# A two-layer trunk on Trainium2: VectorE sums a tile's squares, one matmul takes the mean, the pooling groups run by falling width, and the attention gate has two buffers

## The edit

For each tile VectorE adds the eight blocks of squares, seven additions of 128x512 with the running sum in float32 and the last result in bfloat16, and TensorE does one matmul on the sum. The squares of the second tile are taken in the last two groups of the first tile instead of the first three. The pooling groups run with windows 16, 8, 4, 2 instead of 2, 4, 8, 16; the weights and scales are put in the same order on the host. The bfloat16 copies of x for PLE's gate (`act_copy`) are issued block by block: for tiles 2 and 3 between the gates of the tile before. G alternates between `gb` and a second buffer, which lies in the last block of `y1` at first and in the weight slots later, so that G of step n waits for the readers of step n-2. In the takes the last matmul for a mean, its additions and the last normalized blocks change places, and the first logits of the attention wait for 14 takes instead of 16.

```diff
 SB_SCALE = 64 ** -0.5
-POOL_W = (2, 4, 8, 16)
+GROUPS = (3, 2, 1, 0)
+POOL_W = (16, 8, 4, 2)
 HALO = 16
...
+G_MOVE = (NC_ - 2) * NS + 10
 OUT0 = ((0, 1), (2, 3), (4,), (5, 6, 7))
+NSQ = NC_ - 1
...
     sqb = [sb(f"sqb{i}", [128, TT], BF16, a0) for i in range(2)]
+    sqs = sb("sqs", [128, TT], BF16, a0)
     fixt = sb("fixt", [128, 16], F32, a0)
...
     xc = sb("xc", [128, NC_, TT], BF16, [at_wsl])
+    gb_y = sb("gb_y", [128, 2, TT], F32, [at_y7])
+    gb_w = sb("gb_w", [128, 2, TT], F32, [at_wsl])
     kq0 = [KT2[0], QT2[0]]
+    def gbuf(n):
+        if n % 2 == 0:
+            return gb
+        return gb_y if n < G_MOVE else gb_w
...
         e.wait_ge(d_cst, 16)
-        for c in range(NC_):
-            pe_rms(e, 0, c, 7)
+        pe_rms(e, 0, 7)
         for tt in range(NTT):
...
                     pe_front(e, tt, g + 1)
-                if g < 2 and tt + 1 < NTT:
-                    pe_rms(e, tt + 1, 4 * g, 7)
-                    pe_rms(e, tt + 1, 4 * g + 1, 7)
                 pe_group(e, tt, g)
...
                     pe_out0(e, tt - 1, OUT0[g][0])
-                if g < 2 and tt + 1 < NTT:
-                    pe_rms(e, tt + 1, 4 * g + 2, 7)
-                    pe_rms(e, tt + 1, 4 * g + 3, 7)
                 if tt > 0:
...
                         pe_out0(e, tt - 1, n)
+                if g == (3 if tt == 0 else 2) and tt + 1 < NTT:
+                    pe_rms(e, tt + 1, 7)
         for n in range(NC_):
...
                 pe_ple(e, 0, tt, n)
-                if tt >= 1:
-                    pe_rms(e, NTT + tt - 1, n, 7)
+            if tt >= 1:
+                pe_rms(e, NTT + tt - 1, 7)
...
                 pe_stat(e, t - 1)
-            if t < 4:
-                pe_rms(e, 2 * NTT - 1, 2 * t, 4)
-                pe_rms(e, 2 * NTT - 1, 2 * t + 1, 4)
-        e.wait_ge(v_f, 16)
+            if t == 3:
+                pe_rms(e, 2 * NTT - 1, 4)
+        e.wait_ge(v_f, 14)
         pe_qk(e, 0, 0)
...
-    def pe_rms(e, k, c, bank):
-        if c == 0 and k >= 1:
+    def pe_rms(e, k, bank):
+        if k >= 1:
             e.wait_ge(a_ln, k)
-        if c == 0 and k == 2 * NTT - 1:
+        if k == 2 * NTT - 1:
             e.wait_ge(v_tm, 30)
-        e.wait_ge(a_sq, NC_ * k + c + 1)
-        e.matmul(ps[:, bank, :], ond, sqb[c % 2][:], start=(c == 0), stop=(c == NC_ - 1)).then_inc(p_sq, 1)
+        e.wait_ge(v_sq, NSQ * (k + 1))
+        e.matmul(ps[:, bank, :], ond, sqs[:], start=True, stop=True).then_inc(p_sq, 1)
...
             e.wait_ge(a_g, n)
+        else:
+            e.wait_ge(v_f, 16)
         for h in range(2):
...
                 act_front(e, tt, g)
-                if more and g < 3:
-                    for c in ((0, 1), (2, 3, 4, 5), (6, 7))[g]:
+                for c in ((), (), (0, 1, 2, 3), (4, 5, 6, 7))[g] if tt == 0 else ((0, 1), (2, 3, 4, 5), (6, 7), ())[g]:
+                    if more:
                         act_sq(e, tt + 1, c)
-                if more and g == 2:
+                if more and g == (3 if tt == 0 else 2):
                     act_rstd(e, tt + 1, 7)
-        act_copy(e, 0, 0)
-        act_copy(e, 0, 1)
+        for tt in (0, 1):
+            for c in range(NC_):
+                act_copy(e, 0, tt, c)
         for tt in range(NTT):
...
                 act_sg(e, 0, tt, n)
+                if 1 <= tt < NTT - 1:
+                    act_copy(e, 0, tt + 1, n)
             if tt >= 1:
                 act_rstd(e, NTT + tt - 1, 7)
-            if tt + 2 < NTT:
-                act_copy(e, 0, tt + 2)
...
                 act_sq(e, 2 * NTT - 1, 2 * a + 1)
-            if a == 3:
+            if a == 4:
                 act_rstd(e, 2 * NTT - 1, 4)
...
                 act_pass2(e, t)
-        act_copy(e, 1, 0)
-        act_copy(e, 1, 1)
+        for tt in (0, 1):
+            for c in range(NC_):
+                act_copy(e, 1, tt, c)
         for tt in range(NTT):
...
                 act_sg(e, 1, tt, n)
-            if tt + 2 < NTT:
-                act_copy(e, 1, tt + 2)
+                if 1 <= tt < NTT - 1:
+                    act_copy(e, 1, tt + 1, n)
...
             e.wait_ge(g_xadd, NC_ * tt + c + 1)
-        if NC_ * k + c >= 2:
-            e.wait_ge(p_sq, NC_ * k + c - 1)
+        if c >= 2:
+            e.wait_ge(v_sq, NSQ * k + max(1, c - 2))
+        elif k >= 1:
+            e.wait_ge(v_sq, NSQ * (k - 1) + 6 + c)
         e.activation(out=sqb[c % 2][:], in_=xap(c, tt), func=AF.Square).then_inc(a_sq, 1)
     def act_rstd(e, k, bank):
-        e.wait_ge(p_sq, NC_ * (k + 1))
+        e.wait_ge(p_sq, k + 1)
         if 2 <= k < 2 * NTT - 2:
...
-    def act_copy(e, layer, tt):
-        if tt >= 2:
+    def act_copy(e, layer, tt, c):
+        if c > 0:
+            pass
+        elif tt >= 2:
             e.wait_ge(p_ple, 64 * layer + 16 * (tt - 1))
...
             e.wait_ge(p_qk, 2 * NT)
-        for c in range(NC_):
-            if layer == 0:
-                e.wait_ge(v_om, om_at['o', tt, c] + 1)
-            else:
-                e.wait_ge(v_o1, NC_ * tt + c + 1)
-            e.activation(out=PL[layer]['x1b'][tt % 2][c], in_=xap(c, tt), func=AF.Copy).then_inc(a_x1b, 1)
+            e.wait_ge(v_ae, NT)
+        if layer == 0:
+            e.wait_ge(v_om, om_at['o', tt, c] + 1)
+        else:
+            e.wait_ge(v_o1, NC_ * tt + c + 1)
+        e.activation(out=PL[layer]['x1b'][tt % 2][c], in_=xap(c, tt), func=AF.Copy).then_inc(a_x1b, 1)
...
         e.wait_ge(p_cum, n + 1)
-        if n >= 1:
-            e.wait_ge(v_as, n)
-            e.wait_ge(v_ae, n)
-        e.activation(out=gb[:, :, lo:TT], in_=ps[:, 2:4, lo:TT], func=AF.Exp, scale=-1.0).then_inc(a_g, 1)
+        if n >= 2:
+            e.wait_ge(v_as, n - 1)
+            e.wait_ge(v_ae, n - 1)
+        if n == 1:
+            e.wait_ge(g_xadd, 32)
+        if n == G_MOVE + 1:
+            e.wait_ge(p_f, ready(NC_ - 1, 'q'))
+        e.activation(out=gbuf(n)[:, :, lo:TT], in_=ps[:, 2:4, lo:TT], func=AF.Exp, scale=-1.0).then_inc(a_g, 1)
...
         e = nc.vector
+        for i in range(NSQ):
+            dve_sq(e, 0, i)
         for c in range(NC_):
...
             for g in range(4):
+                if tt + 1 < NTT:
+                    for i in ((), (), (0, 1, 2), (3, 4, 5, 6))[g] if tt == 0 else ((0,), (1, 2, 3, 4), (5, 6), ())[g]:
+                        dve_sq(e, tt + 1, i)
                 if g + 1 < 4:
...
                 dve_tm(e, 0, tt, n)
+                if tt >= 1 and n >= 1:
+                    dve_sq(e, NTT + tt - 1, n - 1)
                 if tt >= 2:
...
         for t in range(16):
-            if t == 3:
-                for c in range(NC_):
-                    dve_xh1(e, 3, c)
+            for i in ((0,), (1, 2), (3, 4), (5, 6))[t] if t < 4 else ():
+                dve_sq(e, 2 * NTT - 1, i)
+            if 4 <= t < 8:
+                dve_xh1(e, 3, 2 * t - 8)
+                dve_xh1(e, 3, 2 * t - 7)
             if t not in act_at:
...
+    def dve_sq(e, k, i):
+        e.wait_ge(a_sq, NC_ * k + i + 2)
+        if i == 0:
+            if 2 <= k < 2 * NTT - 2:
+                e.wait_ge(v_xh, NC_ * (k - 1))
+            elif k >= 2 * NTT - 2:
+                e.wait_ge(p_uz, 64)
+            e.tensor_tensor(rstd[k], sqb[0][:], sqb[1][:], ALU.add).then_inc(v_sq, 1)
+            return
+        e.wait_ge(v_sq, NSQ * k + i)
+        if i == NSQ - 1 and k >= 1:
+            e.wait_ge(p_sq, k)
+        e.tensor_tensor(sqs[:] if i == NSQ - 1 else rstd[k], rstd[k], sqb[(i + 1) % 2][:], ALU.add).then_inc(v_sq, 1)
     def dve_xh0(e, tt, c):
...
                 e.wait_ge(g_xadd, 32)
+            if c == NC_ - 1:
+                e.wait_ge(v_ae, G_MOVE)
             e.tensor_tensor(y1[:, c, cols], ps[:, b, :], lnv[a % 2][:], ALU.mult).then_inc(v_f, 1)
...
             e.wait_ge(p_avs, n)
-        e.scalar_tensor_tensor(ab[1][:, :, lo:TT], E1[n % 2][:, :, lo:TT], -1.0, gb[:, :, lo:TT], ALU.add, ALU.mult).then_inc(v_as, 1)
+        e.scalar_tensor_tensor(ab[1][:, :, lo:TT], E1[n % 2][:, :, lo:TT], -1.0, gbuf(n)[:, :, lo:TT], ALU.add, ALU.mult).then_inc(v_as, 1)
...
             e.wait_ge(p_ave, n)
-        e.tensor_tensor(ab[0][:, :, lo:TT], E0[n % 3][:, :, lo:TT], gb[:, :, lo:TT], ALU.mult).then_inc(v_ae, 1)
+        e.tensor_tensor(ab[0][:, :, lo:TT], E0[n % 3][:, :, lo:TT], gbuf(n)[:, :, lo:TT], ALU.mult).then_inc(v_ae, 1)
```

More of the change, by code:

```diff
@@ L184, in build_program @@
     Vt2 = [sb(f"Vt{i}", [128, 16, 128], BF16, a1) for i in range(2)]
+    at_y7 = a1[0] + (NC_ - 1) * S * 2
     y1 = sb("y1", [128, NC_, S], BF16, a1)
@@ L225, in build_program @@
     g_init = sem("g_init")
-    a_sq, p_sq = sem("a_sq"), sem("p_sq")
+    a_sq, v_sq, p_sq = sem("a_sq"), sem("v_sq"), sem("p_sq")
     a_ln, a_rstd = sem("a_ln"), sem("a_rstd")
@@ L1084, in prep_inputs @@
     vecs[:, V_ANORM:V_ANORM + 8] = col(a_norm[0])
-    vecs[:, V_ASCALE:V_ASCALE + 8] = col(a_scale[0])
+    vecs[:, V_ASCALE:V_ASCALE + 8] = col(f(a_scale[0]).reshape(4, 256)[GROUPS, :].reshape(D))
     vecs[:, V_KVN:V_KVN + 8] = col(kv_norm)
```

(6 more changed lines are left out.)

## What the kernel has to compute

```python
def rms_norm(x, g):
    xf = x.astype(jnp.float32)
    y = xf * lax.rsqrt(jnp.mean(xf * xf, axis=-1, keepdims=True) + EPS)
    return (y * g.astype(jnp.float32)).astype(x.dtype)
# pool_mixer: u, z = split(h @ w_in); in 4 groups of 256 channels, trailing means over
# 2/4/8/16 positions minus u itself give pooled; mixed = pooled @ w_group * scale
#     return (mixed * jax.nn.silu(z)) @ w_out
# stick_breaking_attention, per head, s < t:
#     log_keep = jax.nn.log_sigmoid(-logits)
#     later = lax.cumsum(log_keep, reverse=True) - log_keep
#     a = jnp.exp(jax.nn.log_sigmoid(logits) + later);  out = a @ v
# each layer:
#     x = x + mixer(rms_norm(x))
#     x = x + (p[i] @ ple_w[i]) * jax.nn.sigmoid(x @ ple_gate_w[i])
```

## Where the time went without the edit

| what | before |
|---|---|
| time, median of 3 runs | 1253.85 us (lowest 1253.05) |
| the profiled execution's own time | 1258.81 us |
| its span on the slowest core (core 5) | 1257.8 us |
| busy over the span: TensorE, VectorE, ScalarE | 1098.7, 938.0, 883.6 us |
| 0 to 80 us (start, first tile): TensorE, VectorE, ScalarE busy | 44.89, 35.49, 25.35 us |
| 160 to 210 us (mixer): TensorE, VectorE, ScalarE busy of 50 | 44.32, 36.61, 13.52 us |
| 300 to 420 us (PLE of layer 0, takes, first steps): TensorE busy of 120 | 101.02 us (33.02 + 34.96 + 33.04), granted clock 0.80, 0.79, 0.76 |
| 600 to 800 us (attention): TensorE, VectorE, ScalarE busy of 200 | 178.35, 189.13, 191.17 us |
| 1150 to 1258 us (output projection, PLE of layer 1): TensorE busy of 108 | 102.41 us (50.00 + 52.41) |

### Its profile

One profiled execution on the slowest core, in us unless ns is written; L12 is line 12 of the kernel. 1 busy time (PEld: TensorE's weight loads), 2 busy tenths in 40 slices (PEclk: granted clock), 3 DMA queues, 4 the chain that ended last, 5 costly groups with the idle time before them and its releaser, 6 DMA issues.

```text
span 1257.8 us, 21952 instructions; the slowest of 8 cores (1242.1 to 1257.8 us)
## 1 busy us (share of the span) xinstructions
PE 1098.7 (87%) x5888; PEld 449.4 (36%) x5888; DVE 938.0 (75%) x1208; ACT 883.6 (70%) x1215; POOL 177.2 (14%) x217
## 2 busy tenths in 40 slices
PE   1979889988987999989989989989889887898998
PEld 0324334333333343343343343343343342233443
DVE  0567776522452799999999999999999998996332
ACT  2424232336454989999989989989989988886332
POOL 1015455343510000000000000000000000000335
PEclk9979999998877889999999999999999998898999
DMA  9996667620001000000000000000000001800223
GB/s 177 238 202 158 151 160 163 134 63 9 1 1 34 9 10 18 9 10 17 10 10 18 18 1 18 18 2 17 18 10 10 2 1 28 133 1 13 81 77 125
DMA packets 66758, 68.36 MB, mean 54 GB/s; under 512 B 38608, under 2 KB 54992, under 8 KB 65232
## 3 DMA queue, kind: packets, MB, share of 16 engines
q1 hardware_dynamic: 63472, 50.35, 15.2%
q0 software_dynamic: 2736, 16.25, 7.9%
q10 hardware_dynamic: 432, 0.35, 0.1%
HBM read 66.41 MB, written 16.78 MB: 66 GB/s over the span
## 4 chain that ended last, share of the span: by engine, by line
PE 49%; ACT 16%; DVE 14%; issue 14%; DMA 4%; POOL 1%; DVEq 1%; ACTq 1%; POOLq 0%; SPq 0%
PE ps L496 8%; PE ps L522 7%; ACT E L794 6%; PE ps L450 6%; PE ps L570 5%; PE ps L585 4%; PE ps L610 4%; PE ps L556 4%; PE ps L476 3%; ACT spb L801 3%; DVE ab L1033 3%; PE ps L574 3%; ACT lnv L779 3%; DVE sAB L919 2%; DMA Win<-a_w_in 2%
## 5 line engine op out<-in xcount | busy, mean ns | idle before, releaser
L794 ACT ACTIVATE E<-ps 128x1024 f32<-128x1024 f32 (+1 forms) x320 | 306.4, 958 | 17.0 <-PE ps L574 12.9
L1027 DVE SCALAR_TENSOR_TENSOR ab<-E,gb 128x1024 bf16<-128x1024 f32 (+1 forms) x160 | 178.4, 1115 | 23.7 <-ACT gb L809 19.8
L1017 DVE SCALAR_TENSOR_TENSOR E<-E,U 128x1024 f32<-128x1024 f32 (+1 forms) x160 | 178.7, 1117 | 19.1 <-ACT E L794 5.8
L1033 DVE TENSOR_TENSOR ab<-E,gb 128x1024 bf16<-128x1024 f32 (+1 forms) x160 | 177.6, 1110 | 0.0
L809 ACT ACTIVATE gb<-ps 128x1024 f32<-128x1024 f32 (+1 forms) x160 | 152.6, 954 | 21.6 <-DVE ab L1033 14.0
L801 ACT ACTIVATE spb<-E 128x1024 bf16<-128x1024 f32 (+1 forms) x160 | 159.3, 995 | 12.0 <-DVE E L1017 11.3
L570 PE MATMUL ps<-QT,KT 64*128 64x512 bf16 (+1 forms) x640 | 121.9, 372 | 43.8 <-ACT E L794 36.6
L610 PE MATMUL ps<-ab,Vt 128*64 128x512 bf16 (+1 forms) x704 | 126.7, 372 | 2.7 <-DVE ab L1027 2.1
L450 PE MATMUL ps<-xh,Win 128*128 128x512 bf16 x512 | 121.1, 392 | 6.1 <-DVE xh L893 5.2
L585 PE MATMUL ps<-spb,cstb 128*128 128x256 bf16 (+1 forms) x384 | 90.9, 333 | 32.1 <-ACT spb L801 29.4
L1011 DVE TENSOR_SCALAR U<-E 128x1024 f32<-128x1024 f32 (+1 forms) x160 | 101.5, 634 | 4.1 <-ACT E L794 4.1
(11 more groups left out here) (94 smaller groups left out, 1516.2 us busy)
## 6 DMA issues: line engine op xcount, KB each, us to landing
wst<-w_kv SPq DMA_DIRECT2D x64, 128.0 KB, 3.4
wst<-b_w_in SPq DMA_DIRECT2D x64, 128.0 KB, 3.4
outT<-xT_sb SPq DMA_DIRECT2D x32, 256.0 KB, 2.5
xT_sb<-xT SPq DMA_DIRECT2D x3, 2048.0 KB, 24.4
Win<-a_w_in POOLq DMA_DIRECT2D x4, 1024.0 KB, 31.1
xT_sb<-xT SPq DMA_DIRECT2D x4, 512.0 KB, 14.6
Wout<-a_w_out POOLq DMA_DIRECT2D x1, 2048.0 KB, 65.3
Wgate<-ple_gate_w POOLq DMA_DIRECT2D x1, 2048.0 KB, 83.7
```

The costliest lines, as they stand in the source:

```text
L794: e.activation(out=dst[:, :, lo:TT], in_=ps[:, 0:2, lo:TT], func=AF.Exp).then_inc(a_e, 1)
L1017: e.scalar_tensor_tensor(E1[n % 2][:, :, lo:TT], E1[n % 2][:, :, lo:TT], 1.0, U0[:, :, lo:TT], ALU.add, ALU.mult).then_inc(v_p, 1)
L1027: e.scalar_tensor_tensor(ab[1][:, :, lo:TT], E1[n % 2][:, :, lo:TT], -1.0, gb[:, :, lo:TT], ALU.add, ALU.mult).then_inc(v_as, 1)
L1033: e.tensor_tensor(ab[0][:, :, lo:TT], E0[n % 3][:, :, lo:TT], gb[:, :, lo:TT], ALU.mult).then_inc(v_ae, 1)
```

## Expected

It took ScalarE and VectorE to bound the attention, and TensorE nearly to fill mixer and PLE. Terms 5 + 6 + 6 - 3 + 7 = 21 us, less 1 at the start, gave 1234 us, 8 in 10 between 1214 and 1250.

## On the chip

The edit cost 2.5% of the run time.

The changed kernel takes 1285.01 us (median of 4 runs, lowest 1283.99) beside 1254.03 us before: 1.0247 times as long, 95% interval 1.0224 to 1.027. It is slower by about 31 us. In some executions some cores were granted a lower clock for a long time (in the profiled one of the kernel before, cores 4 and 5 from 315 to 476 us), so the times of the experiments and the ratios leave such executions out, and the stages of the kernel before are read on core 3. The profiled execution of the changed kernel took 1284.84 us.

What follows compares the result with a forecast made beforehand.

Steps and rivals of the forecast that it cites:

- The step that failed: VectorE: 56 additions, 31 us in all, fit where it has room (36.6 of 50 us busy), besides under 1 us at the start.
- The size of an addition: VectorE: each addition about 0.56 us, half of the 1.11 us for 1024 columns.
- TensorE's waits for squares: PLE and takes: of 12.1 us for squares and 5.4 for the sixteenth take, 6 back, less 3 at tile ends.
- Removed matmuls: TensorE: 56 of 64 go, 13 us; only the 21 in the mixer's later tiles count, about 5 us.
- Later squares: Mixer: taking the second tile's squares later should return about 6 us of TensorE's and ScalarE's waits.
- The second G buffer: Attention: ScalarE waited 14.0 us for the one G buffer; half counted as gain, 7 us.
- the wait moves on around the ring: Attention: the next exponential waits for the same product and VectorE is nearly as full, so only half of 14.0 us counts.
- The number 1234: Whole kernel: forecast time of 1234 us, from gains of 21 us less 1 us at the start.
- The rival: PLE: some seven tile ends per stage cost TensorE 3 us or more, attention gains nothing: about 1265 us; over 2% slower 0.04.
- The granted clock of 0.8: PLE: TensorE's granted clock, already 0.8 there, falls further in the slower case.

## Looking back

### Why the prediction was wrong

The main cause: the sums of squares now go through VectorE, and what depends on them waits in the fixed orders of ScalarE, VectorE and TensorE. With the sums put back on TensorE alone the kernel took 1234.2 and 1235.1 us, 50 us less than the changed kernel. With the same 56 additions left on VectorE but nothing waiting for them, and the means from TensorE, it took 1247.3 us (median). So about 13 of the 50 us are VectorE's load, with its collision with GpSimd in PLE (the gated addition of the embedding behind the mixer), and about 37 are the dependence, with the places that squares and means were given for it: squares that wait for a busy VectorE, and a mean that TensorE issues late.

**The step that failed.** The prediction priced VectorE's 56 additions as 31 us "where it has room (36.6 of 50 us busy)", besides under 1 us at the start, that is at nothing. Room over a stretch says nothing of when in VectorE's order an addition comes up. In the mixer ScalarE waited up to 10.0 us for one addition before it could square on, and 13.3 and 13.0 us for the mean, whose matmul TensorE issued about 7 us after the sum was done; the copies that the last group's pooling reads stood behind that, and TensorE then stood 8.7 us in each of two tiles. With only the root of the mean moved behind those copies the kernel took about 1275 us, 9 us less: that part is shown. The rest of the mixer's loss was not taken apart, so which waits make it up stays open; with the root moved, TensorE's output blocks wait 18.4 us for `y`, the mixer's gated product from VectorE, and 8.7 us with the sums on TensorE.

**The size of an addition.** It was taken as 0.56 us, half of a mean of 1.11 us for 1024 columns. That mean mixes two shapes: the trace before has 1.22 us for the full instructions and 0.68 us for those of 512 columns, and the additions took 0.68 us too. The Trainium skill, VectorE: DVE Perf Modes, section on the TRN2 errata, gives (N+151)/0.96 ns for a float32 `tensor_tensor`, measured as 691 ns for 512 columns; for 1024 columns that is 1224 ns by estimate. The trace agrees within 2%. At 0.68 us the 56 additions are 38 us instead of 31, which is not what cost the time.

**PLE.** Six microseconds of TensorE's waits for squares were to come back and 3 to be lost at the tile ends; instead PLE with the first takes (the first projections of layer 1) grew from 104.8 to 114.3 us. The tile ends were the right place, but each in the last two tiles costs TensorE 6.9 us, and the take stage 7.7 us, where the mean waits for the last sum. Besides, VectorE became slower itself: the addition pushed the normalized block into GpSimd's residual addition, 1.75 instead of 0.68 us. With the running sum in PSUM and the addition put last, on the kernel with the root moved, the block took 0.68 us again and the time fell by 6 us, from about 1275 to 1269 us: shown.

**Removed matmuls.** Five us were counted for the 21 that are gone from the mixer's later tiles. TensorE's busy time in the mixer fell by 2.3 us only (202.0 to 199.7 on core 3), while its mean granted clock fell from 0.95 to 0.90 (1.00 is 2.4 GHz, 0.50 is 1.2 GHz), and its idle time grew by 19.1 us. With the eight matmuls back in place the mixer is not longer but shorter, 217.8 instead of 244.3 us (core 4): what they cost was less than what their absence brought.

**Later squares.** Six us were counted for taking the squares of the second tile later, because TensorE stood 28.4 us for squares, of which 11.2 were taken as those of the start. But nearly all of it is the start, as the timeline of the kernel before shows (its first projection begins at 30.31 us):

```profile
11.16 1.11 PE L436 MATMUL ps<-sqb,cstb 128*128 128x512 bf16 x2 [11.16 <-ACT sqb L692]
...
21.51 1.11 PE L436 MATMUL ps<-sqb,cstb 128*128 128x512 bf16 x2 [7.42 <-ACT sqb L692]
26.79 1.10 PE L436 MATMUL ps<-sqb,cstb 128*128 128x512 bf16 x2 [4.17 <-ACT sqb L692]
...
48.65 0.90 PE L436 MATMUL ps<-sqb,cstb 128*128 128x512 bf16 x2 [0.33 <-ACT sqb L692]
...
51.63 0.89 PE L436 MATMUL ps<-sqb,cstb 128*128 128x512 bf16 x2 [1.21 <-ACT sqb L692]
```

For the second tile's squares TensorE stood 1.5 us (0.33 and 1.21), so this term had next to nothing to return. Nor did the first tile get shorter: from its first projection to the point where the projections of the second tile no longer wait it took 51 us before and 52 us after.

**The second G buffer.** Of the 14.0 us for which ScalarE waited to write G, the exponential that VectorE multiplies with in the attention, 7 were counted as gain. The waits ahead of G went away, but ScalarE's waits ahead of the next logarithm, nearly all for VectorE, rose from 12.0 to 19.2 us. From the first to the last G it took 725.7 to 727.1 us on seven cores, and 727.7 to 729.2 before: 1 to 3 us, and from the first logits to the last nothing (730.2 us before, 730.5 after, on core 3). The mechanism (the wait moves on around the ring) was named, and its size underrated.

**What was right by accident.** The number 1234 is that of the change without its sums: groups, copies, G buffer and the earlier first logits gained 19 us together, measured with the sums on TensorE. Of the forecast's terms only that of the G buffer is in this kernel; the order of the groups and the copies block by block had no term at all. By stage it is about 9 us in the mixer, 10 in PLE with the first takes and 4 in the rest of the takes, less some 2 in the stages behind. Which of the parts gives how much was not separated, but for the groups, whose falling order is worth 11 us with the sums on VectorE.

**The rival.** The prediction's way to slower (tile ends in PLE that cost 3 us or more each, and no gain in the attention, 1265 us) had PLE's tile ends right and the attention nearly, and left out the mixer, which on core 4 grew from 227 to 244 us. The granted clock of 0.8 that it started from was core 5's; core 3 was granted 0.93 over the same 300 to 420 us, and in PLE its clock fell from 0.93 to 0.90.

### What to carry to other kernels

An engine with idle time is not an engine with time: before work is moved onto it, follow one item through every in-order queue that it passes, and ask what stands ahead of it there and what stands behind whoever waits for it. A matmul of 0.24 us that waits for one square can be cheaper than an addition on an engine with room that two others wait for. And a change of several parts is best predicted and tried part by part: here one part hid a gain of 19 us.

### What the runs showed of the hardware

A VectorE instruction of 128x512 with both inputs in SBUF took 1.75 us instead of 0.68 when it started while GpSimd was adding two tiles in SBUF (1.52 us). The same place held a VectorE addition with one input in PSUM, and it took 0.69 us. The Trainium skill, SBUF — State Buffer, section Who interferes with whom, states that the two-input kind contends with a GpSimd instruction that reads SBUF, by an exclusive lock, and the kind with one SBUF input does not; the trace agrees in both directions.

In the changed kernel a wait of TensorE cost more than itself. In the third tile (core 6) eight output matmuls behind a wait of 4.04 us took 3.57 us, with the granted clock at 0.50 (1.2 GHz); in the block just before that wait, which itself had none ahead of it, eight took 1.89 us at 1.00 (2.4 GHz). From 160 to 210 us, where TensorE stood 4 and 8.7 us, the mean granted clock was 0.83 to 0.93 on the eight cores, and 0.93 to 1.00 over the same stretch before.
